# Attention's softmax tiles: scaled by GpSimd and turned three steps behind their score, through four buffers

## The chip, the cores and the metric
One core of a Trainium2 chip runs the whole program. The metric is device time in microseconds, the median of several executions. TensorE (PE) multiplies, VectorE (DVE) and ScalarE (ACT) read its results from PSUM, GpSimd (POOL) works on SBUF only, SyncE (SP) issues the DMAs. TensorE's clock is granted at 1.2 or 2.4 GHz.

## The reference
Two layers of a diffusion backbone over 256 latent and 256 context tokens, width 1024, in float32. Each layer has latent attention (16 heads) beside Fourier mixing, gates and an output projection, then a dense SwiGLU (layer 0) or top-2-of-8 experts (layer 1). The change touches the attention alone:

```python
def attend(qn, qr, kn, kr, v):
    s = jnp.einsum('bqhd,bkhd->bhqk', qn, kn) + jnp.einsum('bqhr,bkr->bhqk', qr, kr)
    p = jax.nn.softmax(s.astype(jnp.float32) * SM_SCALE, axis=-1).astype(v.dtype)
    return jnp.einsum('bhqk,bkhd->bqhd', p, v)
```

Latent queries see all 512 keys, context queries the 256 context keys. Layer 1 (the last) has latent queries only.

## The kernel before
Attention works on tiles: 128 queries of one head, with 256 keys (context) or 512 keys (latent). Four tiles (two heads by two blocks of queries) are a unit, whose result is one product with the values. Heads come in four groups of four. Layer 0 has 64 tiles, 16 to a group, where units of 256 and of 512 keys take turns; layer 1 has 32 tiles of 512 keys, 8 to a group.

The steps of a tile are: score on TensorE into PSUM (`score`, L1106); VectorE's maximum over the keys (`top_score`, L2288, reduction at L2291); ScalarE's exponential into one of three buffers of `reg_p`, with the row's sum (`exp`, L1806); VectorE's reciprocal of the sum (`inverse`, L2295); GpSimd's product of the identity with that reciprocal, a diagonal matrix of 128x128, into `p_inv` (L2758); the turn (`turn`, L1119), which multiplies each 128x128 block of exponentials by the diagonal on TensorE, so that the block comes out transposed and divided by its sum; ScalarE's copy of the turned tile to `p_t` (`turned`, L1816); and, once four tiles are there, the product with the values (`pv`, L1129) and VectorE's copy of its result (`values`, step "take"). Every matmul is issued by a helper at L842. A float32 product is two records of the trace (two passes), a transpose through `pe.transpose` is one; such transposes occur in the kernel before in `turn_tile` (L933), for normalised tokens.

The order is written out by `merged_plan` (L310): one list of steps, which each engine walks through in order, taking the steps that concern it. Step i holds the score of tile i, the norm (reciprocal and diagonal) of tile i-1, the turn of tile i-2, pv at i%4==2, and take at i%4==3. The next group's eight fills (queries and keys of its heads, values) are spread among the tiles of a group: one after each tile in layer 1, one after every second in layer 0. Fills 0, 1, 2 are products for the queries, 3 and 5 for the keys, 6 and 7 for the values; fill 4 is the permutation for rope: GpSimd multiplies by the cosines (L2750), VectorE by the sines, and VectorE then adds the two in four instructions (L2284), which wait for GpSimd. The copies out of a fill are ScalarE's and VectorE's. The first score of a group waits for all its fills, and the first copies of a fill that overwrite a buffer wait for the pv that read it.

At the end of a layer's attention the first weight chunks of the merge are split in two parts already: ScalarE's part (`split_hi`, L1638) is tied to the turn of the 12th, 8th and 4th last tile, those of VectorE (L2082) and GpSimd (L2733) to the norm of the 9th, 5th and last. The merge begins once the last pv has been copied.

Of the kernel before, what the change touches and what calls it, by code (L numbers as in the profile page):

```python
# [29 lines left out]
P = 128  # L30
# [279 lines left out]
def merged_plan(l):  # L310

    streams = (0, 1) if l == 0 else (1,)
    tiles, units = [], []
    for g in range(4):  # L320
        for pair in range(2):
            for s in streams:
                u = len(units)
                units.append((g, pair, s))
                tiles += [(u, g, 2 * pair + h, h, s, qt) for h in range(2) for qt in range(2)]
    per_group = len(tiles) // 4
    plan = [("fill", 0, i) for i in range(8)]
    for i in range(len(tiles) + 4):
        if i < len(tiles):
            plan.append(("score", i))  # L330
        if 1 <= i <= len(tiles):
            plan.append(("norm", i - 1))
        if 2 <= i < len(tiles) + 2:
            plan.append(("turn", i - 2))
        if i >= 6 and i % 4 == 2:
            plan.append(("pv", i // 4 - 1))
        if i >= 7 and i % 4 == 3:
            plan.append(("take", i // 4 - 1))

        g, at = divmod(i, per_group)  # L340
        if g < 3:
            step = per_group // 8
            if at % step == step - 1:
                plan.append(("fill", g + 1, at // step))
    return plan, tiles, units


def build(nc, w, out):
    ctx = ExitStack()
    with ctx:  # L350
# [35 lines left out]
        stat = ctx.enter_context(nc.sbuf_tensor("stat", [P, 80], F32))  # L386
        p_inv = ctx.enter_context(nc.sbuf_tensor("p_inv", [P, 3, P], F32))
        bn = stat[:, 0:12].rearrange("p (a b) -> p a b", a=2)
# [3 lines left out]
        s_top, s_neg, s_sum, s_inv = (stat[:, 28 + 4 * i:32 + 4 * i] for i in range(4))  # L392
        c_sigm = stat[:, 48:48 + 2 * KD]
        psum = ctx.enter_context(nc.psum_tensor("psum", [P, 8, 512], F32))

# [23 lines left out]
        a_t = reg_q[:, 0:FT * NTOK].rearrange("p (f n) -> p f n", f=FT)  # L419

        v_sb = reg_v[:, :].rearrange("p (b k n) -> p b k n", b=2, k=4)
        ln_rows = reg_v[:, :].rearrange("p (a n) -> p a n", a=2)
# [412 lines left out]
        def _(pe):  # L835
# [228 lines left out]
            def attention(l):  # L1064
# [54 lines left out]
                def turn(c):  # L1119
# [5 lines left out]
                    for k in range(nt):  # L1125
                        mm(psum[:, 4 + c % 2, k * P:(k + 1) * P], reg_p[:, c % 3, k * P:(k + 1) * P], p_inv[:, c % 3, :],
                           start=True, stop=True, sig=t_mm if k == nt - 1 else None)

# [480 lines left out]
        def _(act):  # L1609
# [129 lines left out]
            for l in range(DEPTH):  # L1739
# [66 lines left out]
                def exp(c):  # L1806
                    s = tiles[c][4]
                    nk = CTX if s == 0 else NTOK
                    act.wait_ge(s_max, 64 * l + c + 1)
                    if c >= 3:  # L1810
                        act.wait_ge(t_mm, 64 * l + c - 2)
                    act.activation(reg_p[:, c % 3, 0:nk], psum[:, 2 + c % 2, 0:nk], ACT.Exp,
                                   bias=s_neg[:, c % 4:c % 4 + 1], scale=SM_SCALE,
# [912 lines left out]
        def _(pool):  # L2726
# [9 lines left out]
            for l in range(DEPTH):  # L2736
# [7 lines left out]
                for step in plan:  # L2744
# [7 lines left out]
                    elif step[0] == "norm":  # L2752
                        c = step[1]
                        pool.wait_ge(s_rec, 64 * l + c + 1)
                        if c >= 3:

                            pool.wait_ge(t_mm, 64 * l + c - 2)
                        pool.tensor_scalar(p_inv[:, c % 3, :], ident, s_inv[:, c % 4:c % 4 + 1],  # L2758
                                           1.0, ALU.mult, ALU.mult).then_inc(s_nrm, 1)
                        if len(tiles) - c in (9, 5, 1):  # L2760
                            split_lo(q_m + 2 - (len(tiles) - c) // 4)
# [120 lines left out]
```

## Time and profile before

| | us |
|---|---|
| median of 3 runs | 2295.16 (2291.82 to 2299.52) |
| the profiled execution's own time | 2293.47 |
| its span in the profile | 2291.6 |
| TensorE busy, share of the span | 92% |
| VectorE, ScalarE, GpSimd | 43%, 33%, 25% |

Layer 0's attention runs from about 149 to 314 us of the span, layer 1's from about 1018 to 1124. In a row of the timeline the columns are start, length, engine, line, operation, what it writes and reads, shapes and count; brackets hold the idle time ahead of it and what ended it. PE is TensorE's matmuls, PEld its weight loads. Matmuls are pipelined: each record is longer than the time that it holds the engine, which is seen from the start of the next.

### The profile page before, as it was taken

The numbers are of one execution on the slowest core, as the hardware profiler recorded it, in microseconds if no ns is written. First come the engines' busy times: TensorE is split into PE (matmuls) and PEld (weight loads), VectorE is DVE, ScalarE is ACT, GpSimd is POOL, SyncE is SP. The second block draws the span as 40 slices with busy tenths as digits, with TensorE's granted clock in tenths as the row PEclk, the third lists the DMA queues.
The fourth block names the chain that finished last, engine by engine and source line by source line (L and its number), as shares of the span: only waits on it lengthen the run. The fifth ranks groups of instructions, "written<-read, shape, count | busy, mean of one in ns | idle before, by whom it ended". The sixth has DMA issues, their size and how long they took to land.

```text
span 2291.6 us, 34062 instructions
## 1 busy us (share of the span) xinstructions
PE 2102.9 (92%) x13509; PEld 1468.3 (64%) x13509; DVE 975.8 (43%) x1458; ACT 749.6 (33%) x999; POOL 577.7 (25%) x346
## 2 busy tenths in 40 slices
PE   6999989997999999989888499999999999999886
PEld 3455567776877778856677366666565666666564
DVE  2235432268222336744325643333444333355455
ACT  2034542234121234234533132323332323234442
POOL 0001122251122234111235013333213333223341
PEclk8999999999999999999999699999999999999997
DMA  7310114552354445411176168999978999979993
GB/s 275 97 42 20 37 37 149 186 180 92 113 182 165 140 136 192 136 42 37 58 251 206 36 281 357 403 402 417 381 282 340 390 406 421 383 325 410 421 420 140
DMA packets 158819, 514.91 MB, mean 225 GB/s; under 512 B 8492, under 2 KB 72108, under 8 KB 115524
## 3 DMA queue, kind: packets, MB, share of 16 engines
q1 hardware_dynamic: 158660, 512.69, 58.9%
q8 instruction: 112, 1.84, 0.3%
q14 instruction: 47, 0.39, 0.0%
HBM read 511.61 MB, written 1.05 MB: 224 GB/s over the span
## 4 chain that ended last, share of the span: by engine, by line
PE 66%; issue 16%; DVE 6%; POOL 6%; DMA 4%; ACT 2%; SPq 0%; POOLq 0%; DVEq 0%; ACTq 0%
PE psum L842 65%; POOL w_lo L2781 3%; POOL p_inv L2758 2%; DMA ring<-in_w_mod 1%; DVE w_lo L2082 1%; ACT w_hi L1638 1%; DMA ring<-in_w_out 1%; DMA ring<-in_w_in 1%; DMA ring<-in_w_ao 1%; DMA e_ring<-in_experts 0%; PE psum L1537 0%; POOL h_t L2766 0%; PE psum L933 0%; POOL w_lo L2733 0%; POOL reg_r L2750 0%
## 5 line engine op out<-in xcount | busy, mean ns | idle before, releaser
L2781 POOL TENSOR_TENSOR w_lo<-e_ring,w_hi 128x512 fp32r<-128x512 f32 x92 | 216.4, 2354 | 529.3 <-PE psum L842 335.5
L2733 POOL TENSOR_TENSOR w_lo<-ring,w_hi 128x512 fp32r<-128x512 f32 (+1 forms) x88 | 201.2, 2288 | 548.8 <-ACT w_hi L1638 548.6
L842 PE MATMUL psum<-e_ring,reg_q 128*32 128x128 f32 (+3 forms) x4272 | 303.6, 333 | 12.4 <-DVE reg_q L2650 3.3
L2082 DVE TENSOR_TENSOR w_lo<-ring,w_hi 128x1536 fp32r<-128x1536 f32 (+1 forms) x88 | 162.5, 1852 | 328.9 <-ACT w_hi L1638 328.8
L1638 ACT ACTIVATE w_hi<-ring 128x2048 fp32r<-128x2048 f32 (+1 forms) x88 | 160.9, 1834 | 345.0 <-DMA ring<-in_w_in 81.0
L842 PEld LDWEIGHTS psum<-e_ring,reg_q 128*32 128x32 f32 (+1 forms) x4272 | 182.4, 120 | 118.3 <-issue 66.1
L2082 DVE TENSOR_TENSOR w_lo<-e_ring,w_hi 128x1536 fp32r<-128x1536 f32 x92 | 171.7, 1870 | 159.6 <-PE psum L842 137.1
L1986 ACT ACTIVATE w_hi<-e_ring 128x2048 fp32r<-128x2048 f32 x92 | 175.7, 1912 | 176.7 <-DMA e_ring<-in_experts 175.6
L842 PE MATMUL psum<-h_hi,w_hi 128*128 128x512 f32 (+1 forms) x400 | 149.4, 374 | 11.3 <-issue 9.4
L842 PE MATMUL psum<-h_lo,w_hi 128*128 128x512 f32 (+1 forms) x400 | 147.1, 368 | 0.0
L842 PE MATMUL psum<-h_hi,w_lo 128*128 128x512 f32 (+1 forms) x400 | 147.0, 367 | 0.0
L842 PE MATMUL psum<-e_more,reg_q 128*64 128x256 f32 (+3 forms) x1328 | 140.4, 401 | 0.0
L842 PE MATMUL psum<-reg_q 96*128 96x512 f32 (+4 forms) x300 | 124.8, 542 | 16.0 <-ACT reg_v L1803 7.4
L842 PE MATMUL psum<-w_hi,xg_hi 128*128 128x512 f32 x336 | 135.1, 402 | 3.9 <-ACT w_hi L1986 3.9
L842 PE MATMUL psum<-w_hi,xg_lo 128*128 128x512 f32 x336 | 132.1, 393 | 0.0
L2781 POOL TENSOR_TENSOR w_lo_more<-e_more,w_hi 128x512 fp32r<-128x512 f32 x34 | 77.7, 2285 | 177.8 <-PE psum L842 154.3
L842 PEld LDWEIGHTS psum<-p_inv,reg_p 128*128 128x128 f32 x640 | 83.3, 191 | 60.3 <-POOL p_inv L2758 41.1
L1986 ACT ACTIVATE w_hi<-e_more 128x2048 fp32r<-128x2048 f32 x34 | 65.1, 1914 | 152.1 <-DMA e_more<-in_experts 131.5
L842 PE MATMUL psum<-p_inv,reg_p 128*128 128x128 f32 x640 | 90.8, 280 | 17.2 <-POOL p_inv L2758 16.9
L2758 POOL TENSOR_SCALAR p_inv<-const,stat 128x128 f32<-128x128 f32 x96 | 44.5, 463 | 224.3 <-DVE stat L2297 224.3
L2291 DVE TENSOR_REDUCE stat<-psum 128x1 f32<-128x512 f32 (+1 forms) x96 | 57.8, 602 | 99.2 <-PE psum L842 98.7
L842 PEld LDWEIGHTS psum<-e_more,reg_q 128*64 128x64 f32 (+1 forms) x1328 | 61.5, 122 | 56.8 <-issue 39.2
(310 smaller groups left out, 3801.9 us busy)
## 6 DMA issues: line engine op xcount, KB each, us to landing
e_ring<-in_experts SPq DMA_DIRECT2D x240, 1024.0 KB, 9.7
e_more<-in_experts SPq DMA_DIRECT2D x96, 1024.0 KB, 9.5
ring<-in_w_mod SPq DMA_DIRECT2D x48, 1024.0 KB, 7.9
ring<-in_w_in SPq DMA_DIRECT2D x22, 1024.0 KB, 5.3
ring<-in_w_ff_down SPq DMA_DIRECT2D x22, 1024.0 KB, 5.0
ring<-in_w_out SPq DMA_DIRECT2D x12, 1024.0 KB, 5.1
ring<-in_w_ff_gate SPq DMA_DIRECT2D x11, 1024.0 KB, 5.4
ring<-in_w_ff_up SPq DMA_DIRECT2D x11, 1024.0 KB, 5.5
```

Of the source, the lines that this page charges most:

```text
L842: ins = pe.matmul(o, lhs, rhs, start=start, stop=stop, **kw)
L1638: act.activation(w_hi[:, q % HIS, 0:size], ring[:, n % SLOTS, 0:size], ACT.Copy).then_inc(hi_ok, 1)
L1986: act.activation(w_hi[:, (n_split + t) % HIS, :], e_slot[slot], ACT.Copy).then_inc(hi_ok, 1)
L2082: return dve.tensor_tensor(dst, src, hi.bitcast(F32), ALU.subtract)
L2291: link(dve.reduce_max(s_top[:, c % 4:c % 4 + 1], psum[:, 2 + c % 2, 0:nk], AX.X))
L2733: pool.tensor_tensor(w_lo[:, n % SLOTS, a:size], ring[:, n % SLOTS, a:size], w_hi[:, q % HIS, a:size].bitcast(F32), ALU.subtract).then_inc ...
L2758: pool.tensor_scalar(p_inv[:, c % 3, :], ident, s_inv[:, c % 4:c % 4 + 1], 1.0, ALU.mult, ALU.mult).then_inc(s_nrm, 1)
L2781: pool.tensor_tensor(lo_slot[slot][:, LO_DVE:SLOT], e_slot[slot][:, LO_DVE:SLOT], w_hi[:, (n_split + t) % HIS, LO_DVE:SLOT].bitcast(F32), ...
```

## The change
`reg_p`'s three buffers and a fourth, `p_last`, form `p_buf`. GpSimd no longer writes a diagonal: it multiplies the exponentials of a tile (128x512 or 128x256) in place by the reciprocals. The turn is a transpose against the identity, and comes three steps after its score. Pv and take move one step with it, the plan is one step longer, and in layer 1 fills 1 to 6 come one step later (no fill after the second tile of a group, two after the last). In layer 0 the fills stay in their places.

```diff
-    for i in range(len(tiles) + 4):
+    for i in range(len(tiles) + 5):
...
-        if 2 <= i < len(tiles) + 2:
-            plan.append(("turn", i - 2))
-        if i >= 6 and i % 4 == 2:
+        if 3 <= i < len(tiles) + 3:
+            plan.append(("turn", i - 3))
+        if i >= 7 and i % 4 == 3:
             plan.append(("pv", i // 4 - 1))
-        if i >= 7 and i % 4 == 3:
-            plan.append(("take", i // 4 - 1))
+        if i >= 8 and i % 4 == 0:
+            plan.append(("take", i // 4 - 2))
...
-            if at % step == step - 1:
-                plan.append(("fill", g + 1, at // step))
+            for j in range(8):
+                if at == (2 * j + 1 if step == 2 else j + (0 < j < 7)):
+                    plan.append(("fill", g + 1, j))
...
-        p_inv = ctx.enter_context(nc.sbuf_tensor("p_inv", [P, 3, P], F32))
+        p_last = ctx.enter_context(nc.sbuf_tensor("p_last", [P, 512], F32))
...
+        p_buf = [reg_p[:, 0, :], reg_p[:, 1, :], reg_p[:, 2, :], p_last[:, :]]
...
-                        mm(psum[:, 4 + c % 2, k * P:(k + 1) * P], reg_p[:, c % 3, k * P:(k + 1) * P], p_inv[:, c % 3, :],
-                           start=True, stop=True, sig=t_mm if k == nt - 1 else None)
+                        ins = pe.transpose(psum[:, 4 + c % 2, k * P:(k + 1) * P], p_buf[c % 4][:, k * P:(k + 1) * P],
+                                           ident)
+                    ins.then_inc(t_mm, 1)
...
-                    if c >= 3:
-                        act.wait_ge(t_mm, 64 * l + c - 2)
-                    act.activation(reg_p[:, c % 3, 0:nk], psum[:, 2 + c % 2, 0:nk], ACT.Exp,
+                    if c >= 4:
+                        act.wait_ge(t_mm, 64 * l + c - 3)
+                    act.activation(p_buf[c % 4][:, 0:nk], psum[:, 2 + c % 2, 0:nk], ACT.Exp,
...
                         pool.wait_ge(s_rec, 64 * l + c + 1)
-                        if c >= 3:
-
-                            pool.wait_ge(t_mm, 64 * l + c - 2)
-                        pool.tensor_scalar(p_inv[:, c % 3, :], ident, s_inv[:, c % 4:c % 4 + 1],
+                        pool.tensor_scalar(p_buf[c % 4][:, 0:nk], p_buf[c % 4][:, 0:nk], s_inv[:, c % 4:c % 4 + 1],
                                            1.0, ALU.mult, ALU.mult).then_inc(s_nrm, 1)
```

## Rows read from the trace of the kernel before

**Rows 1.** The page: the chain that ended last, by line.
```profile
PE psum L842 65%; POOL w_lo L2781 3%; POOL p_inv L2758 2%; DMA ring<-in_w_mod 1%; DVE w_lo L2082 1%; ACT w_hi L1638 1%; DMA ring<-in_w_out 1%; DMA ring<-in_w_in 1%; DMA ring<-in_w_ao 1%; DMA e_ring<-in_experts 0%; PE psum L1537 0%; POOL h_t L2766 0%; PE psum L933 0%; POOL w_lo L2733 0%; POOL reg_r L2750 0%
```
**Rows 2.** The tile p_inv: ns min/median/max; then who waited (us, times).
```profile
L2758 POOL TENSOR_SCALAR p_inv<-const,stat x96: 366/374/1804, 152.3 to 1118.4; 128x128 f32<-128x128 f32 x96
...
  PE psum L842: 16.9, 25
```
**Rows 3.** Timeline of layer 1, second group, fill 4 and what follows.
```profile
1054.48 1.02 PE L842 MATMUL psum<-reg_q 96*128 96x512 f32 x2
...
1055.34 1.05 PE L842 MATMUL psum<-p_inv,reg_p 128*128 128x128 f32 x8
...
1055.54 0.69 DVE L2291 TENSOR_REDUCE stat<-psum 128x1 f32<-128x512 f32 x1 [0.17 <-PE psum L842]
...
1056.23 0.60 PE L842 MATMUL psum<-reg_r,const 128*128 128x256 f32 x2
...
1057.75 1.71 DVE L2284 TENSOR_TENSOR reg_q<-reg_r 32x256 f32<-32x256 f32 x4 [0.46 <-POOL reg_r L2750]
...
1059.49 0.69 DVE L2291 TENSOR_REDUCE stat<-psum 128x1 f32<-128x512 f32 x1
...
1060.40 0.69 ACT L1812 ACTIVATE reg_p<-psum,stat 128x512 f32<-128x512 f32 x1 [2.69 <-DVE stat L2292]
...
1060.97 1.16 PE L842 MATMUL psum<-p_inv,reg_p 128*128 128x128 f32 x8 [0.67 <-POOL p_inv L2758]
...
1061.08 0.59 ACT L1822 ACTIVATE reg_q<-psum 128x512 f32<-128x512 f32 x1
...
1062.06 1.95 PE L842 MATMUL psum<-reg_q,reg_v 128*64 128x256 f32 x16
```
**Rows 4.** Timeline, TensorE: first scores of the third and fourth group, layers 0, 1.
```profile
231.30 0.70 PE L842 MATMUL psum<-reg_q 96*128 96x256 f32 x2 [1.00 <-ACT reg_v L1803]
...
272.92 0.70 PE L842 MATMUL psum<-reg_q 96*128 96x256 f32 x2 [1.00 <-ACT reg_v L1803]
...
1041.44 1.13 PE L842 MATMUL psum<-reg_q 96*128 96x512 f32 x2 [1.00 <-ACT reg_v L1803]
...
1068.68 1.12 PE L842 MATMUL psum<-reg_q 96*128 96x512 f32 x2 [1.00 <-ACT reg_v L1803]
```
**Rows 5.** Timeline, TensorE's weight loads: transposes of a normalised tile.
```profile
532.79 1.02 PEld L933 LDWEIGHTS psum<-const,reg_q 128*128 128x128 f32 x8
```
**Rows 6.** Groups of GpSimd's instructions, 100 to 320 us: busy us, mean ns.
```profile
L2750 POOL TENSOR_TENSOR reg_r<-reg_r,const 128x512 f32<-128x512 f32 x4 | 5.1, 1266 | 22.2 <-ACT reg_r L1794 22.2
...
L2740 POOL COPY reg_q<-reg_r 32x512 f32<-32x512 f32 x4 | 3.1, 818 | 111.7 <-DVE reg_r L2252 111.7
```
**Rows 7.** Timeline of layer 0, third group, at fill 4.
```profile
256.80 2.78 DVE L2284 TENSOR_TENSOR reg_q<-reg_r 32x512 f32<-32x512 f32 x4
256.85 1.49 PEld L842 LDWEIGHTS psum<-reg_q,reg_v 128*64 128x64 f32 x16
...
260.82 0.71 PE L842 MATMUL psum<-p_inv,reg_p 128*128 128x128 f32 x4 [1.40 <-POOL p_inv L2758]
```
**Rows 8.** Timeline of the last groups: splits beside GpSimd, and the last pv.
```profile
297.98 1.74 DVE L2082 TENSOR_TENSOR w_lo<-ring,w_hi 128x1536 fp32r<-128x1536 f32 x1
...
298.15 1.80 POOL L2758 TENSOR_SCALAR p_inv<-const,stat 128x128 f32<-128x128 f32 x1 [1.20 <-DVE stat L2297]
...
310.54 3.56 PE L842 MATMUL psum<-reg_q,reg_v 128*64 128x256 f32 x16 [0.69 <-ACT reg_q L1822]
...
1114.64 1.91 ACT L1638 ACTIVATE w_hi<-ring 128x2048 fp32r<-128x2048 f32 x1
...
1122.09 1.95 PE L842 MATMUL psum<-reg_q,reg_v 128*64 128x256 f32 x16 [0.69 <-ACT reg_q L1822]
```
**Rows 9.** Ahead of attention: TensorE's timeline, then a window (busy us, PEclk, DMA share, GB/s).
```profile
145.88 2.80 PE L842 MATMUL psum<-ring,lat_kv 128*128 128x256 f32 x8 [2.83 <-DVE reg_q L2284]
...
150.00:153.00 3.00, 3.00 (x7) 1.70 (x6) 1.23 (x5) 1.75 (x5) 0.38 (x1) 0.50 0.00 0
```

## Prediction: what bounds it, the change part by part, rivals and chances
> **What bounds the kernel now.** I read the chain of work that ended last first, because it names the lines that cost time at the end: matmuls hold 65% of it, and GpSimd's diagonal (p_inv, L2758) 2% [rows 1], about 46 us of the span. The change touches only attention, so I then asked the tile p_inv who waits for it: TensorE stood idle for 16.9 us, 25 times, until a diagonal was there [rows 2]. Ahead of each such stop the modelled end of the last matmul hides another 0.17 us (1.02 us of a record, 0.86 to the next [rows 3]), so the true loss is some 21 us. Then I took the timeline of one stretch of layer 1 [rows 3] to see which engine is late. A score of 512 columns holds TensorE for 0.86 us (1054.48 to 1055.34), a turn of four tiles by the diagonal 0.89 us (1055.34 to 1056.23). The reduction starts 1.06 us after the score, the exponential 0.91 us after the reduction, and ScalarE's next instruction 0.68 us after that; so a score may follow the second one ahead of it by some 2.7 us, 1.35 us a tile, less than the 1.75 us that score and turn take. Only where VectorE is held up does TensorE wait: the four rope additions (L2284, 1.71 us) push the reduction to 1059.49, and with it the reciprocal, the diagonal and the turn at 1060.97, which waited 0.67 us. In layer 0 the additions are 2.78 us long and the turn waits 1.40 us [rows 7]. Last I took the group of heads as a whole: from its first score to the next group's it is 27.24 us in layer 1 (8 tiles) and 41.62 us in layer 0 (16 tiles) [rows 4]. Each such score waits 1.00 us for the last copy of a fill.
>
> **The turn itself.** The nearest row is the transposes of normalised tiles against the same identity, L933: eight weight loads in 1.02 us, 0.13 us each [rows 5], so four take 0.51 us and two 0.26 us, against 0.89 and 0.45. That frees 0.38 us on each of 64 tiles and 0.19 us on 32, 30 us of TensorE at most.
>
> **GpSimd's scaling.** It grows from 128x128 (median 374 ns [rows 2]) to 128x512 or 128x256. No row has this form. Below: the copy of 32x512, one input, 818 ns; above: the product of 128x512 with two inputs, 1266 ns [rows 6]; still lower, if only elements beyond a fixed part count, some 0.6 us (an estimate). I take 0.8 us, as the copy also reads one input of 512 columns, and 0.5 us for 256. Four buffers and a turn one step later hide it nearly everywhere: a tile lasts 2.4 to 3.4 us [rows 4], and the turn has one whole step more. It shows in one place: at fill 4 GpSimd scales first and then does rope's product, on which VectorE's additions wait; they start about 0.45 us later. The scaling is also held up by VectorE: beside a VectorE subtraction of 1.74 us the diagonal took 1.80 us instead of 0.37 [rows 8]. In order the rope additions come after it, so only the three splits at a layer's end meet it. The Trainium skill (GPSIMD Engine Reference, Elementwise side-by-side cycle accounting) says that a body of at most two operations runs at 1.03 cycles an element; with its 1.2 GHz that is an estimate of 0.44 us plus dispatch, and by it the sum would be about 2 us better. The trace's nearest rows stand above that.
>
> **A new wait, the pv behind its copy.** Pv moves one step with the turns, and the first score of every fourth step with it. Its last turned tile is copied out by ScalarE in the step before, behind that step's exponential. In layer 1, fill 4 moves a step later too, so the additions lie just ahead of the reduction whose exponential stands ahead of that copy. Counting from the start of fill 4: GpSimd scales (0.8), then rope's product (1.27 us for 512 columns [rows 6], for the 256 of this layer an estimated 0.7), additions from 2.35 to 4.1; reduction to exponential 0.91, then 0.68, then copy 0.6, so pv can start at about 6.35. TensorE reaches it after fill 4 (0.43), two scores, two turns and fill 5: 0.43+1.72+1.02+0.86 = 4.0. So it waits 2.35 us, where the turn waited 0.7 to 0.84 before. In layer 0 fill 4 stays in its step, and pv, which before ran beside the additions (256.85, not waiting at all [rows 7] since only the turn behind it did), now waits for them: additions end 5.1 us after fill 4 starts, reduction to exponential 0.65 (256 columns), then 0.47, copy 0.6: pv at 6.95; TensorE is there at 2.46. That is 4.5 us of waiting against 1.7. The other three pv of a layer-0 group lose the fill that hid their copy and wait about 0.8, 0.6 and 0.6 us.
>
> **The sum, a group at a time.** Layer 1 before: scores 6.9, turns 7.1, two pv 3.8, fills seven times 0.86 and 0.43, 6.4; 24.2 of 27.24 us [rows 3, 4]. After: turns 4.1, so 21.2, plus the wait at pv 2.35 and at the group's end 0.9: 24.4, less by 2.8. The first group has one pv and one turn less and gives 2.2. Layer 0 before: scores 10.3, turns 10.7, pv 5.8, fills 9.4, 36.2 of 41.62. After: turns 6.2, so 31.7, plus 4.5, 2.0 and 0.9: 39.1, less by 2.5 or 2.6. The last groups have no fills. There the turns wait about 0.5 us a tile on the diagonal, which goes, and a latency bound takes its place. ScalarE's split (1.91 us [rows 8]) is tied to the turn's place and comes one step later, ahead of VectorE's split, which still comes with the norm: both then delay the next tile, and at the very end the last split stands ahead of three copies. On the other side the last pv but one now covers the last score's chain. Step by step I get 33.7 us in place of 37.6 to the last pv in layer 0 (310.54), and 22.2 in place of 26.2 in layer 1 (1122.09). Together: layer 0 3 x 2.6 + 3.9 = 11.7; layer 1 2.2 + 2 x 2.8 + 4.0 = 11.8; 23.5 us.
>
> **The clock.** After 2.83 us without work TensorE's granted clock fell to 0.50 (1.2 GHz), with its work already back [rows 9]. In layer 0 the last pv ran in 3.56 us, in layer 1 in 1.95 [rows 8]; one fall thus cost 1.6 us. A wait of 4.5 us in each of three groups of layer 0 is longer than that of rows 9, so I count three falls at 1.6, 4.8 us. That is a bound from below; a fall over work twice as long costs twice that, some 3.4 us, the bound from above. The waits of 2.35 us in layer 1 I leave at full clock. What follows attention starts earlier as a whole: the weights of merge are fetched as slots are freed, so nothing there holds back the gain.
>
> Forecast: 23.5 - 4.8 = 18.7 us less. Against the profiled execution (2293.47, span 2291.6) 2274.8, against the median of runs (2295.16) 2276.5; I say 2275.
>
> **Rivals.** (a) The old waits vanish and no new one comes, because ScalarE's copy is not in the way as I reckon: the turns' 30 us and most of 21 us of waiting are gained, some 45 us, 2249. For it speaks that the copy itself is only 0.59 us [rows 3]; against it the fixed order in which ScalarE takes it. Chance 0.13. (b) GpSimd's scaling takes 1.8 us for 512 columns, as the one held up by VectorE did [rows 8]: the additions come 1.0 us later in layer 1 and 0.5 in layer 0, each tail 2 us, 3 + 1.5 + 4 = 8.5 in all, and of 18.7 us 10 stay, 2284. Its two-input product of 1.27 us speaks against. Chance 0.12. (c) The slower one: TensorE's clock. If turns by transpose and the waits at pv leave too little work for full clock, it falls at each pv of the groups, 24 in all, of which I take 14 that wait 0.6 us or more behind no fill; at 3.4 us each that is 48 us against 23.5: 2318. It decides from seven such falls on. Against it: with waits of 1.4 us and turns of the old kind the clock stayed up. The Trainium skill (TensorE: Matmul & The Clock Gate, Part 4: PE-mode transpose) says that transposes don't count as work for the clock. By it a group of layer 1 would keep only 17 of 24 us of counted work; no stretch of this trace has transposes for long. Chance 0.08. (d) The change does not do what it says: in this place an f32 transpose costs the two passes of a product. Then the turns' 28 us are missing from the 23.5 and the time is about 2298. The eight records of L933 where eight products leave sixteen speak against. Chance 0.05.
>
> **Range and chances.** My forecast has 0.62. A measurement here tells 0.3% (7 us) from no change. Faster by more: 0.62, 0.13 and over half of (b), 0.82; within: the rest of (b) and some of (d), 0.09; slower: 0.09. Range: GpSimd at 0.6 us and one clock fall fewer down, half of (a): 2256; GpSimd near 2 us, falls of 3.4 us: 2288.
>
> **What would show it.** Turns of four at 0.5 us; scaling at 0.8 and 0.5 us; no wait of TensorE on L2758 outside the last groups; pv waiting for the copy L1822 by 4.5 us after the additions in layer 0 and 2.3 in layer 1; groups of 39 and 24.4 us; granted clock below 1 in layer 0. Wrong if pv does not wait, if the scaling exceeds 1.3 us, or if the clock falls elsewhere.

## The result, and the profile after

| | before | after |
|---|---|---|
| median of 20 runs, us | 2294.68 (2286.59 to 2299.52) | 2288.61 (2281.29 to 2295.14) |
| ratio, 95% interval | | 0.9973 (0.9963 to 0.9984) |
| profiled execution, us | 2293.47 | 2292.12 |
| its span, us | 2291.6 | 2290.1 |

The change gains 6 us, 0.27%. The forecast was 19 us less. Most of the steps that I had priced in attention show in the profile near their price; most of what attention gained is given back in a place that the change never touches.

The page of the kernel after: busy times, packets of the instruction queue, and the chain of work that ended last by line (it answers to [rows 1]; lines after the first hunks stand 1 to 3 higher than before).
```profile
PE 2073.0 (91%) x13189; PEld 1434.6 (63%) x13189; DVE 973.9 (43%) x1458; ACT 746.8 (33%) x999; POOL 600.6 (26%) x346
...
q8 instruction: 109, 1.79, 0.3%
...
PE psum L844 69%; POOL w_lo L2782 3%; DMA e_ring<-in_experts 2%; DMA ring<-in_w_mod 1%; DVE w_lo L2085 1%; ACT w_hi L1641 1%; DMA ring<-in_w_out 1%; DVE reg_q L2287 1%; DVE stat L2294 1%; PE psum L1128 1%; ACT reg_q L1825 0%; DMA ring<-in_w_in 0%; DMA ring<-in_w_ao 0%; PE psum L1540 0%; POOL h_t L2767 0%
```
GpSimd's 2% for the diagonal have left the chain, ScalarE's turned copy (L1825) and the rope additions (L2287) have entered it. The instruction queue moved 109 packets of 16 KB of code; before it moved 112. That looked like nothing; but where such a block of code begins turned out to matter.

To see where the time went I cut both spans at the same pieces of work: the first score of layer 0, the first product of merge, the first score of layer 1, the first product of merge, the first product of the experts, and their last. Windows of the kernel before; the columns are the stretch, its length, busy time and count of PE, PEld, DVE, ACT, POOL, then the mean granted clock, DMA share, GB/s.
```profile
149.37:315.85 166.48, 150.32 (x782) 95.07 (x783) 80.03 (x240) 89.85 (x221) 35.59 (x70) 0.98 0.09 26
315.85:1018.39 702.54, 674.92 (x3146) 533.33 (x3146) 303.26 (x338) 205.72 (x223) 171.91 (x78) 0.98 0.43 141
1018.39:1125.25 106.86, 95.53 (x526) 63.82 (x527) 50.61 (x136) 57.86 (x125) 21.99 (x38) 1.00 0.13 40
1125.25:1330.99 205.74, 152.92 (x1021) 131.73 (x1021) 91.42 (x178) 60.93 (x82) 49.59 (x25) 0.86 0.51 176
1330.99:2237.34 906.35, 871.91 (x7400) 561.14 (x7400) 375.74 (x451) 295.41 (x286) 286.99 (x122) 0.99 0.93 377
```
The same windows of the kernel after:
```profile
150.27:310.33 160.06, 128.59 (x591) 72.47 (x591) 79.08 (x240) 88.00 (x221) 49.40 (x70) 0.95 0.09 27
310.33:1016.24 705.91, 677.22 (x3147) 535.54 (x3147) 303.27 (x338) 205.55 (x223) 171.81 (x78) 0.98 0.42 140
1016.24:1112.96 96.72, 82.28 (x398) 48.56 (x399) 50.45 (x136) 57.69 (x125) 32.26 (x38) 0.98 0.14 44
1112.96:1319.34 206.38, 154.14 (x1021) 132.87 (x1021) 91.19 (x178) 61.02 (x82) 49.58 (x25) 0.86 0.51 176
1319.34:2237.16 917.82, 874.97 (x7400) 562.86 (x7400) 375.23 (x451) 294.87 (x286) 285.91 (x122) 0.98 0.92 372
```
Layer 0's attention gained 6.4 us, layer 1's 10.1, together 16.6 of the 18.7 forecast. The experts lost 11.5, with the same 7400 records of matmuls. The middle (702.5 and 705.9) moves by some 3 us from one profile of the same kernel to the next (705.0 in a second profile of the kernel before), and layer 0's attention too (162.7 there, 163.3 in a second profile of the kernel after); the experts' phase moved by 1.4 at most (907.7 and 917.0).

Within attention, first the turns and the scaling. Groups by form of the kernel after (busy us, mean ns, idle time ahead), then a turn of four tiles in TensorE's timeline and what follows it.
```profile
L2759 POOL TENSOR_SCALAR reg_p<-reg_p,stat 128x512 f32<-128x512 f32 x48 | 33.1, 691 | 65.2 <-DVE stat L2300 65.2
...
L1128 PEld LDWEIGHTS psum<-const,reg_p 128*128 128x128 f32 x240 | 30.3, 140 | 28.1 <-issue 25.0 <-POOL reg_p L2759 1.0
...
L2759 POOL TENSOR_SCALAR reg_p<-reg_p,stat 128x256 f32<-128x256 f32 x24 | 11.5, 478 | 34.0 <-DVE stat L2300 34.0
```
```profile
165.14 0.60 PE L1128 MATMUL psum<-const,reg_p 128*128 128x128 f32 x4
165.58 0.60 PE L844 MATMUL psum<-reg_q 96*128 96x256 f32 x2
```
The record of a weight load lasts 0.14 us, but the next instruction starts 0.44 us after a turn of four: a transpose holds TensorE 0.11 us. A turn of four by the diagonal held it 0.89 us [rows 3], so the transposes free some 36 us in all (an estimate: 0.45 us on 64 tiles, half of that on 32). The scaling takes 0.69 us for 512 columns and 0.48 for 256. Then the new wait in layer 0, at fill 4 of the second group (answers to [rows 7]), and the clock in two windows behind it:
```profile
208.60 1.27 POOL L2753 TENSOR_TENSOR reg_r<-reg_r,const 128x512 f32<-128x512 f32 x1
...
209.97 2.78 DVE L2287 TENSOR_TENSOR reg_q<-reg_r 32x512 f32<-32x512 f32 x4 [0.94 <-POOL reg_r L2753]
...
213.43 0.47 ACT L1815 ACTIVATE reg_p<-psum,stat 128x256 f32<-128x256 f32 x1 [4.32 <-DVE stat L2295]
...
213.89 0.59 ACT L1825 ACTIVATE reg_q<-psum 128x512 f32<-128x512 f32 x1
...
214.53 3.48 PE L844 MATMUL psum<-reg_q,reg_v 128*64 128x256 f32 x16 [4.70 <-ACT reg_q L1825]
```
```profile
215.00:218.00 3.00, 3.00 (x17) 1.48 (x13) 0.00 (x0) 0.21 (x1) 0.00 (x0) 0.55 0.02 5
218.00:221.00 3.00, 3.00 (x12) 1.46 (x11) 1.69 (x5) 0.71 (x2) 0.00 (x0) 1.00 0.00 0
```
Pv waits 4.70 us for the copy, which stands behind the exponential, the reduction and the additions; then the clock is at half speed and the pv takes 3.48 us instead of 1.95. And layer 1, TensorE's first scores of the third and fourth group and pvs (answers to [rows 4], whose two rows of layer 1 are the second and third group's, and to [rows 8]):
```profile
1058.82 1.95 PE L844 MATMUL psum<-reg_q,reg_v 128*64 128x256 f32 x16 [2.21 <-ACT reg_q L1825]
1063.38 1.12 PE L844 MATMUL psum<-reg_q 96*128 96x512 f32 x2 [0.69 <-ACT reg_v L1806]
...
1087.63 1.12 PE L844 MATMUL psum<-reg_q 96*128 96x512 f32 x2 [0.69 <-ACT reg_v L1806]
...
1109.80 1.95 PE L844 MATMUL psum<-reg_q,reg_v 128*64 128x256 f32 x16 [0.69 <-ACT reg_q L1825]
```
A group takes 24.25 us (1063.38 to 1087.63), the tail 22.17 (to 1109.80), and pv waits 2.21.

Now the experts. A loop works off pairs of jobs, each engine jumping back to its start. Timeline at that jump, before:
```profile
1682.52 1.20 PE L842 MATMUL psum<-w_lo_more,at_hi 128*128 128x512 f32 x4
...
1686.71 3.40 PE L842 MATMUL psum<-e_ring,reg_q 128*64 128x256 f32 x16 [2.99 <-issue]
```
and after, with the instruction queue from 1673 to 1683 us (packets, MB, share):
```profile
1672.16 1.20 PE L844 MATMUL psum<-w_lo_more,at_hi 128*128 128x512 f32 x4
...
1678.83 0.88 DVE L2595 TENSOR_SCALAR reg_q<-reg_q 128x128 f32<-128x128 f32 x4 [5.65 <-issue]
...
1682.52 2.83 PE L844 MATMUL psum<-e_ring,reg_q 128*64 128x256 f32 x12 [9.16 <-issue]
```
```profile
q8 instruction: 2, 0.03, 1.2%
```
Nobody releases TensorE there ("issue"): its matmuls stand 9.16 us where they stood 2.99. Behind it comes more time at the lower clock. A window of before, from the jump on, and one of after:
```profile
1683.00:1690.00 7.00, 4.01 (x20) 2.14 (x18) 1.48 (x7) 0.00 (x0) 0.00 (x0) 0.76 0.92 344
```
```profile
1680.00:1690.00 10.00, 7.48 (x45) 5.79 (x46) 4.55 (x6) 4.90 (x4) 2.85 (x1) 0.73 0.92 383
```
After, the clock was 0.66 over the 7 us ahead of that window too. By these means TensorE was at half clock for some 3.4 us before and some 10.2 us after (estimates). So 6.2 of the 11.5 us are the stop itself; the rest goes with the lower clock, over the whole phase 0.98 in place of 0.99, and was not taken apart further. The records of the instruction queue, 16 KB each, give the order: before, one block was fetched at 1683.62, and the loop's first instruction ran at 1686.40, its first weight load at 1686.68. After, a block was fetched at 1674.08, the loop's first instruction ran at 1676.50 and one more at 1676.61, then nothing; the fetch of a second block starts at 1679.86, and work began at 1682.49. It is as if the loop's head now stood two instructions ahead of the end of a block. The change makes 320 products of the turns (each two weight loads and two matmuls in the records) into 320 transposes (one of each), so 640 instructions ahead of that loop are gone and all code behind them moved. The Trainium skill (Runtime: NRT & Kernel Launch, Instruction fetch mechanics) says that instructions come in blocks of 16 KiB, 256 instructions, and that a taken branch to a block that isn't held must wait for its fetch. The trace agrees with the size, 16 KB a packet, and shows a wait of about 3 us at the jump even before the change. 640 is two and a half times 256, so the place of the head in its block moves by half a block.

### The profile page after: what moved, and what is told of

It is laid out like the page before. It is cut to its first block, busy times and chain, and to the rows that moved or that the text cites. A ratio compares the mean times of both kernels' runs of the same rounds, so it can differ in the third digit from the quotient of the medians.

```text
span 2290.1 us, 33330 instructions
## 1 busy us (share of the span) xinstructions
PE 2073.0 (91%) x13189; PEld 1434.6 (63%) x13189; DVE 973.9 (43%) x1458; ACT 746.8 (33%) x999; POOL 600.6 (26%) x346
## 4 chain that ended last, share of the span: by engine, by line
PE 71%; issue 9%; DVE 7%; DMA 5%; POOL 4%; ACT 3%; SPq 0%; DVEq 0%; POOLq 0%; ACTq 0%
PE psum L844 69%; POOL w_lo L2782 3%; DMA e_ring<-in_experts 2%; DMA ring<-in_w_mod 1%; DVE w_lo L2085 1%; ACT w_hi L1641 1%; DMA ring<-in_w_out 1%; DVE reg_q L2287 1%; DVE stat L2294 1%; PE psum L1128 1%; ACT reg_q L1825 0%; DMA ring<-in_w_in 0%; DMA ring<-in_w_ao 0%; PE psum L1540 0%; POOL h_t L2767 0%
## 5 line engine op out<-in xcount | busy, mean ns | idle before, releaser
L2736 POOL TENSOR_TENSOR w_lo<-ring,w_hi 128x512 fp32r<-128x512 f32 (+1 forms) x88 | 205.8, 2340 | 551.6 <-ACT w_hi L1641 551.6
L844 PE MATMUL psum<-g_hi,w_hi 128*128 128x512 f32 (+1 forms) x256 | 88.5, 346 | 9.4 <-issue 3.5
L844 PEld LDWEIGHTS psum<-h_hi,w_hi 128*128 128x128 f32 x400 | 77.8, 195 | 29.7 <-issue 15.5
L844 PE MATMUL psum<-h_t,ring 128*128 128x512 f32 (+2 forms) x256 | 93.1, 525 | 3.0 <-ACT h_t L1699 2.4
L844 PE MATMUL psum<-g_lo,w_hi 128*128 128x512 f32 (+1 forms) x256 | 87.4, 341 | 0.0
```

Of the source, the lines that this page charges most:

```text
L844: ins = pe.matmul(o, lhs, rhs, start=start, stop=stop, **kw)
L2736: pool.tensor_tensor(w_lo[:, n % SLOTS, a:size], ring[:, n % SLOTS, a:size], w_hi[:, q % HIS, a:size].bitcast(F32), ALU.subtract).then_inc ...
```

## The experiments

Eleven kernels, of 5 to 12 executions each. Medians, and ratios against the kernel before on the same chip, whose medians were 2294.11 (a, b, c), 2294.6 (d to g) and 2295.2 us (h, k, j), so that small differences between two groups of runs are best read from the ratios; in the last columns, from each profile, the two attentions and the experts' phase, cut as above (before: 166.5, 106.9, 906.4).

| kernel | median us | ratio (95%) | layer 0 | layer 1 | experts |
|---|---|---|---|---|---|
| a_before | 2295.11 | 1.0004 (0.9992 to 1.0017) | 162.7 | 106.8 | 907.7 |
| a_after | 2286.86 | 0.9960 (0.9945 to 0.9975) | 163.3 | 95.1 | 917.0 |
| b_two_behind | 2310.37 | 1.0063 (1.0043 to 1.0084) | 161.3 | 107.4 | 917.1 |
| c_diag_three | 2283.84 | 0.9950 (0.9930 to 0.9971) | 166.4 | 100.4 | 906.9 |
| d_head_start | 2280.07 | 0.9928 (0.9904 to 0.9953) | 160.4 | 95.1 | 910.7 |
| e_before_head_end | 2300.92 | 1.0029 (1.0010 to 1.0047) | 166.5 | 106.9 | 913.0 |
| f_pv_later | 2289.64 | 0.9971 (0.9953 to 0.9988) | 154.7 | 106.9 | 916.8 |
| g_pv_later_head | 2284.91 | 0.9952 (0.9935 to 0.9970) | 155.0 | 101.2 | 909.4 |
| h_product_turns | 2290.29 | 0.9981 (0.9966 to 0.9996) | 168.2 | 101.4 | 907.1 |
| k_later_product | 2289.64 | 0.9978 (0.9964 to 0.9992) | 157.1 | 108.7 | 909.2 |
| j_later_l0_head | 2269.72 | 0.9887 (0.9862 to 0.9912) | 154.9 | 99.9 | 906.4 |

**Both kernels again.**

> The kernel before, unchanged, timed against itself. In the two profiles at hand attention gains 16.5 us (6.4 in layer 0, 10.1 in layer 1), but 3.3 us of it are gone before layer 1's attention and 10.8 more in the experts' phase (906 us before, 918 after). Theory 1 (chance): the stages outside attention vary by several us from one execution to the next, and the profile of before fell on a short experts' phase; then this profile shows it nearer 912 to 918. Theory 2 (the change itself makes the later stages longer): this profile shows 906 again, within 2 us. Ratio 1.000 within 0.002.

> The changed kernel, unchanged. Theory 1: the experts' phase comes out anywhere from 906 to 918 us, attention again shorter by 16 to 17 us, ratio 0.997 or lower. Theory 2: again 918 within 2 us.

The control lies on the kernel before. Its layer 0 took 162.7 us in place of 166.5, with the clock at 1.00 in place of 0.98, so single clock falls make some 4 us between profiles. The kernel after repeats its median (2286.86) and, to a microsecond, the 917 of the experts: the second theory, in which the change itself makes the later stages longer. Attention doesn't repeat as well. In this pair of profiles layer 0 gained nothing (163.3 against 162.7, with the clock at 0.92 against 1.00) and layer 1 11.7 us, so attention gained 11.1 here and 16.6 in the first pair.

**Turns by transpose, but the plan of before.** The one edit against the kernel after is the old plan:
```diff
-        if 3 <= i < len(tiles) + 3:
-            plan.append(("turn", i - 3))
+        if 2 <= i < len(tiles) + 2:
+            plan.append(("turn", i - 2))
```
(pv, take and layer 1's fills go back with it.)

> Plain turns of tiles that GpSimd scaled, four buffers, but the plan of before: turn two steps behind the score, pv at the old place, fills at the old places. Theory A (my prediction's: pv in the changed plan waits for ScalarE's copy, which the fill used to hide): here pv does not wait, the turn does, for the scaling of 0.69 us; the 30 us of shorter turns stay less about 0.3 us more waiting a tile where it waited before, some 10 us; about 15 to 20 us less than before in attention, at least as good as the change. Rival B (the third step is what brings the gain): attention gains under 8 us.

It is slower than the kernel before, and layer 1 gained nothing at all, which I had not expected. Attention is 0.8 to 4.7 us shorter than in the two profiles of the kernel before: rival B (under 8 us) was right. The median, 2310.37, is more than the phases explain: two executions took about 2301 us, the profiled one (2302.70) among them, and four about 2311, of which no trace was kept. TensorE's waits in its layer-1 attention (us, times, longest):
```profile
PE psum L1127 <- POOL reg_p L2758: 9.3, 9, 1.9
PE psum L843 <- ACT reg_v L1805: 5.0, 4, 1.5
PE psum L1127 <- POOL p_last L2758: 4.9, 3, 2.0
```
TensorE comes sooner to a turn whose scaling is 0.3 us longer than the diagonal was: 14.2 us of waits on GpSimd stand where the kernel before had 6.2 in this stretch, and the clock is 0.95 in place of 1.00. So the third step, with the moved fills, is part of the gain: without it the transposes bring nothing in layer 1. What the moved fills alone bring was not tried.

**Diagonals, but the new plan and four buffers.** Against the kernel after:
```diff
-                        ins = pe.transpose(psum[:, 4 + c % 2, k * P:(k + 1) * P], p_buf[c % 4][:, k * P:(k + 1) * P],
-                                           ident)
-                    ins.then_inc(t_mm, 1)
+                        mm(psum[:, 4 + c % 2, k * P:(k + 1) * P], p_buf[c % 4][:, k * P:(k + 1) * P], p_inv[:, c % 4, :],
+                           start=True, stop=True, sig=t_mm if k == nt - 1 else None)
```
and GpSimd writes the diagonal as before.

> The plan of the change (three behind, four buffers, fills moved) with the diagonal products of before. Theory A: the old waits for GpSimd (21 us) go, but the waits of pv come (some 20 us, less where the longer turn hides the copy, 0.4 us each), so attention is within 5 us of before. Rival B: it gains 10 us or more by itself.

This kernel, with nothing of the transposes, has a lower median than the whole change. Its attention is 2.7 to 6.5 us shorter than before, nearer to theory A (within 5) than to its rival (10 or more), though the median fell by 10.3. Its layer 1 has 6.4 us of the 10 to 12; its experts' phase is that of the kernel before. Of all kernels so far the experts took 906 to 908 us where the turns are products (program of full length) and 917 where they are transposes, whatever the plan. That made a clean question: transposes, time of arrival, or the place of the code.

**The loop's place, both ways.** In the kernel after, and with 239 in place of 0 in the kernel before:
```diff
-            with pe.Fori(0, twos) as g:
+            with nc.Fori(0, twos, engines=[pe.engine], head_slot={pe.engine: 0}) as g:
```
The number is the slot, of 256 in an instruction block, at which the loop's first instruction is put. The computation is the same; TensorE's records show one more branch ahead of the loop.

> The changed kernel, in which the first instruction of TensorE's loop over pairs of jobs is put at the start of an instruction block (one alignment ahead of the loop; the computation is the same). Theory 'placement': the changed kernel lost some 10 us in the experts' phase (from the first expert matmul to the last 917.9 us against 906.3 before), because its program is 640 instructions shorter on TensorE and the loop's first instruction now lies near the end of an instruction block, so that the jump back waits for two fetches in turn. Then this kernel needs about 907 us there, the idle stretch of 9.2 us at the jump back falls to about 3 us, and the whole is 2278 us, 0.993 of the kernel before. Rival 'time': the loss comes from the transposes or from the earlier arrival at that phase; then it stays at 917 us and 2288 us in all.

> The kernel before, with one edit: the first instruction of TensorE's loop over pairs of jobs is put 17 instructions ahead of the end of a 256-instruction block. Nothing of attention is changed. Theory 'placement': the jump back costs two fetches in turn, the experts' phase grows from 906 to about 916 us and the whole to about 2304 us, 1.004 of the kernel before. Rival 'time': no change, 2295 us and 906 us.

Timeline at the jump in the changed kernel with the loop at a block's start:
```profile
1675.94 1.20 PE L844 MATMUL psum<-w_lo_more,at_hi 128*128 128x512 f32 x4
...
1680.48 1.98 PE L844 MATMUL psum<-e_ring,reg_q 128*64 128x256 f32 x8 [3.34 <-issue]
```
and in the kernel before with the loop 17 instructions ahead of a block's end:
```profile
1684.39 0.62 PEld L842 LDWEIGHTS psum<-e_ring,reg_q 128*64 128x64 f32 x7 [2.99 <-issue]
1684.42 1.05 PE L842 MATMUL psum<-e_ring,reg_q 128*64 128x256 f32 x7 [2.58 <-issue]
...
1690.43 1.97 PE L842 MATMUL psum<-e_ring,reg_q 128*64 128x256 f32 x8 [4.96 <-issue]
```
The stop falls from 9.16 to 3.34 us in the one; in the other a second stop of 4.96 us appears after exactly seven records of matmuls, which with their seven weight loads are 14 of the 17 instructions. The medians follow: 2280.07 against 2286.86 and 2288.61 for the kernel after, and 2300.92 against 2294.6 for the one before. Theory "placement" expected 2278 and 2304, its rival 2288 and 2295. So the place of the code is shown as the cause, in both directions, with attention untouched. All 13 profiles agree: the four with transposes and the loop left where it fell stop for some 5 to 6 us behind the first instructions of the loop, and so does the one moved there on purpose; the five with products and the three with the head at a block's start do not, whatever turns the tiles and whenever the phase begins. The sizes were less than the 10 us I gave it: by the medians 6.8 or 8.5 us in the one, 6.3 in the other. The experts' phase came down to 910.7 us, not to 907, in a profile that fell on the slowest of six executions (2289.96 us).

**Pv one step later.** Against the kernel after:
```diff
-        if i >= 7 and i % 4 == 3:
-            plan.append(("pv", i // 4 - 1))
-        if i >= 8 and i % 4 == 0:
+        if i >= 8 and i % 4 == 0:
+            plan.append(("pv", i // 4 - 2))
+        if i >= 9 and i % 4 == 1:
             plan.append(("take", i // 4 - 2))
```

> The changed kernel with each pv, and the taking of its result, one step later; everything else as in the changed kernel. Theory 'copy': what layer 0 failed to gain is TensorE waiting in pv for ScalarE's turned copy (20.8 us in layer 0's attention, 7.3 us in layer 1's) and three clock falls after the longest of these; one step of slack removes most of it. Layer 0's attention 160 to about 145 us, layer 1's 97 to about 91 us, the whole some 18 us less than the changed kernel, 2270 us (0.989 of the kernel before), with its experts' phase still at about 917 us. Rival 'chain': the step itself is bound by the chain reduction, exponential, copy; then the wait only moves to the next score or turn and the whole is within 4 us of the changed kernel.

> Both edits: pv one step later, and the loop's first instruction at the start of an instruction block. By 'placement' and 'copy' together about 2260 us, 0.985 of the kernel before; by 'placement' alone 2278; by 'copy' alone 2270; by the two rivals 2288.

Layer 0's attention and layer 1's, of the first of the two (windows as above):
```profile
149.26:303.97 154.71, 132.73 (x591) 74.60 (x591) 80.31 (x240) 87.36 (x221) 49.49 (x70) 0.91 0.09 28
...
1011.15:1118.09 106.94, 90.04 (x399) 51.35 (x399) 50.55 (x136) 57.46 (x125) 32.50 (x38) 0.90 0.13 40
```
The wait for the copy is nearly gone in layer 0 (0.7 us ahead of a pv, where it was 20.8 ahead of all), but 13.0 us of waiting for an exponential stand in its place (L1815, 7 times, up to 3.1 us), ahead of the next score: the chain behind the additions is late for whoever comes next. So each theory had a part of it: 5 to 8 us gained, not 15. Layer 1 lost all it had won in the one kernel and over half in the other, 95 to 97 us becoming 106.9 and 101.2. Nothing in the whole was left: 2289.64 is within the 4 us of the rival "chain", and the second kernel, at 2284.91 us, met none of its four numbers and was no faster than the loop's place alone. In layer 0 the clock is about what it was, 0.91 in both where the kernel after has 0.95 and 0.92. In layer 1 it is 0.90 and 0.97, where the kernel after has 0.98 and 1.00. In the first of the two it fell behind a stretch in which TensorE had been busy for 13.70 of 14 us, and then the same place in the second kernel:
```profile
1011.00:1025.00 14.00, 13.70 (x50) 7.92 (x51) 8.42 (x24) 8.77 (x21) 4.15 (x6) 1.00 0.25 75
1025.00:1039.00 14.00, 11.31 (x42) 6.18 (x41) 4.00 (x12) 5.59 (x13) 2.07 (x3) 0.76 0.25 74
```
```profile
1022.46:1036.46 14.00, 11.30 (x57) 7.07 (x56) 6.15 (x19) 7.73 (x19) 3.47 (x5) 1.00 0.25 76
```
The waits in the second window are short, on copies of fills, 1.53 and 1.06 us. The kernel before had waits of 1.0 us on such copies [rows 4], and its clock stayed up in layer 1. The second kernel has the same order, the same transposes and the same two waits there, and its clock stayed at 1.00: what decides between the two is not in these rows.

**Products with the identity in place of transposes,** in the kernel after and in the one with the later pv:
```diff
-                        ins = pe.transpose(psum[:, 4 + c % 2, k * P:(k + 1) * P], p_buf[c % 4][:, k * P:(k + 1) * P],
-                                           ident)
+                        mm(psum[:, 4 + c % 2, k * P:(k + 1) * P], p_buf[c % 4][:, k * P:(k + 1) * P], ident,
+                           start=True, stop=True, sig=t_mm if k == nt - 1 else None)
```

> The changed kernel with one edit: the turn is a product of the scaled tile with the identity instead of a transpose; plan, buffers and GpSimd's scaling stay. TensorE's program has its old length again, so the loop of the experts' phase lies where it lay before. A turn of four tiles should take 0.89 us instead of 0.51, 28 us more of TensorE's time in attention. Theory 'latency': from the changed kernel's transposes only part of that is left, as TensorE waits for the chain in layer 0 anyhow: layer 0's attention some 3 to 6 us longer than the changed kernel's 160 to 163 us, about 166 as in the kernel with diagonals three behind; layer 1's about 100 us; the experts' phase at 907 us; 2284 us in all (0.995 of the kernel before). Theory 'clock' (transposes hold the clock less than products do): the stretches at half clock in layer 0 are fewer than the changed kernel's five (20.5 us of them), and the time comes to 2280 us or less. Rival 'throughput': all 28 us come back and the whole is 2306 us.

> The kernel with pv one step later, and turns that are products with the identity instead of transposes. With transposes that kernel had stretches at half clock in layer 1's attention (3 of 6.8 us each beside the first) with TensorE busy 13.7 of 14 us ahead of the first of them, and layer 1's attention took 107 us. Theory 'clock': it was the transposes that let the clock fall there. Then with products layer 1 has none of the three, its attention takes about 100 us in spite of 9.7 us more turning, and layer 0 (34 us at half clock with transposes) loses most of its own; the experts' phase is at 907, the whole about 2275 us. Rival 'waits': the clock falls because of the short waits at the fills' copies, whatever turns the tiles; then the falls are as many as with transposes, layer 1 takes 110 us or more and the whole is about 2290 us.

The first answers what the transposes alone bring. By the profiles their undoing costs 8.1 us in layer 0 and 4.7 in layer 1 (168.2 and 101.4, against 160.1 and 96.7), about a third of the some 36 us of turning that come back, and returns 10.8 in the experts. (Against the second profile of the kernel after, 163.3 and 95.1, it is 4.9 and 6.3.) "Latency" was right in kind, with attention a little slower than its 166 and 100; by the medians (2290.29, expected 2284) the undoing costs some 1.7 to 3.4 us in all. "Throughput", at 2306, is out. So is "clock", at 2280 or less: with products layer 0 ran at a mean clock of 0.94, with transposes at 0.95 and 0.92. The attentions of the second, then the stretch of its layer 1 at which the clock had fallen in one of the kernels with transposes:
```profile
149.65:306.71 157.06, 143.64 (x782) 96.41 (x783) 80.11 (x240) 87.69 (x221) 49.57 (x70) 0.99 0.09 28
...
1008.02:1116.67 108.65, 97.18 (x526) 65.38 (x527) 50.71 (x136) 57.65 (x125) 32.50 (x38) 0.97 0.13 40
```
```profile
1025.00:1039.00 14.00, 12.45 (x70) 8.53 (x70) 4.04 (x14) 7.42 (x18) 2.89 (x5) 1.00 0.26 75
```
In layer 0 the clock is 0.99 where the same plan with transposes has 0.91, in all three kernels that had it. But more than the kind of turn differs: as the turns last longer, the score behind the additions waits 1.97 us for its exponential, where it waited 3.11 with transposes. In layer 1 it is 0.97, against 0.90 in one kernel with transposes and 0.97 in the other. The Trainium skill (TensorE: Matmul & The Clock Gate, Part 4: PE-mode transpose) says that a transpose doesn't count as busy in the same way. Layer 0 fits that, but these runs do not separate it from the shorter waits, and in the plan of the change products did not bring a higher clock. The time did not follow as I had expected (2275): 2289.64 is what the rival "waits" gave (2290). What the clock gave back, the longer turns took, 157 us for 155 in layer 0. And layer 1 took 108.7 us, 7.3 more than with products and the pv in its place. TensorE's waits there, without the one of the merge behind them, are 10.8 us against 6.5, and one fall of the clock (0.76 over 14 us) costs some 3.4 more (an estimate). The largest new wait is ahead of the last group's first score:
```profile
1084.09 1.91 ACT L1640 ACTIVATE w_hi<-ring 128x2048 fp32r<-128x2048 f32 x1
1085.89 1.08 ACT L1805 ACTIVATE reg_v<-psum 128x512 f32<-128x512 f32 x2
...
1087.02 2.07 PE L844 MATMUL psum<-reg_q 96*128 96x512 f32 x2 [2.85 <-ACT reg_v L1805]
```
ScalarE splits a weight chunk of merge ahead of the last fill's copy. It does so with the pv in its place too, but there TensorE has the pv to run meanwhile and waits 0.69 us.

**Later pv in layer 0 alone, and the loop in its place.**
```diff
+    late = 1 if l == 0 else 0
-    for i in range(len(tiles) + 5):
+    for i in range(len(tiles) + 5 + late):
...
-        if i >= 7 and i % 4 == 3:
-            plan.append(("pv", i // 4 - 1))
-        if i >= 8 and i % 4 == 0:
-            plan.append(("take", i // 4 - 2))
+        if i >= 7 + late and (i - late) % 4 == 3:
+            plan.append(("pv", (i - late) // 4 - 1))
+        if i >= 8 + late and (i - late) % 4 == 0:
+            plan.append(("take", (i - late) // 4 - 2))
```

> The changed kernel with pv one step later in layer 0 alone (layer 1 as in the changed kernel) and the experts' loop at the start of an instruction block. From the parts measured one by one: layer 0's attention 155 us (160.4 with the loop's place alone), layer 1's 95 to 97, the experts' phase 910: about 5 us less than with the loop's place alone, 2275 us, 0.991 of the kernel before. If layer 1's loss with the later pv came through layer 0's shift in time and not through its own order, layer 1 takes 101 us or more and the whole is 2281 us.

```profile
150.07:304.99 154.92, 132.91 (x591) 74.61 (x591) 80.07 (x240) 87.50 (x221) 49.80 (x70) 0.91 0.09 28
...
1007.73:1107.64 99.91, 85.45 (x398) 50.02 (x399) 50.48 (x136) 57.88 (x125) 32.38 (x38) 0.95 0.14 43
...
1313.92:2220.32 906.40, 872.19 (x7400) 561.06 (x7400) 374.29 (x451) 295.63 (x286) 289.51 (x122) 0.99 0.93 376
```
2269.72 us, 0.9887 of the kernel before: the lowest of all, some 10 us below the kernel with the loop's place alone, though the two come from different sets of six executions each and the intervals overlap (0.9862 to 0.9912, 0.9904 to 0.9953). Layer 0 kept its 155 us; layer 1, with the order of the changed kernel, took 99.9 with a few falls of the clock, between my two cases; the experts came to 906.4. That the later pv in layer 0 brought the 10 us is not shown: by the profiles the two attentions together take 254.8 us, and 255.5 with the loop's place alone.

## Why the prediction missed

Expected: 18.7 us less. Measured: 6.1 by the medians of 20 runs, 7.3 by the later set.

**The turn** (0.51 us for four tiles): 0.44. I had divided the length of a row of weight loads, which is longer than they hold the engine. **GpSimd's scaling** (0.8 and 0.5 us): 0.69 and 0.48, so the four buffers hide it as said; b_two_behind shows what it costs where they don't. The 256 more columns cost 213 ns (691 less 478), so some 0.26 us belong to every instruction (an estimate from these two rows). The Trainium skill (GPSIMD Engine Reference, Elementwise side-by-side cycle accounting) gave 1.03 cycles an element, which at 1.2 GHz is an estimate of 0.22 us for 256 columns; that slope the trace bears out. **The new wait at pv** (4.5 us in layer 0, 2.35 in layer 1): 4.70 and 2.21, and 0.5 to 0.7 at the others. The order of ScalarE's queue, counted row by row, gave it. **A group** (39.1 us in layer 0, with 1.6 for the clock 40.7; 24.4 in layer 1): 40.9 (186.96 to 227.85 us) and 24.25. In layer 1 this is partly luck: the turns took 3.5 us and not 4.1, and what I had priced at 17.1 us (scores, pv and fills) took about 17.5. **Layer 1's tail** (22.2): 22.17. **Layer 0's tail** (33.7): 36.9. Here a step was wrong. TensorE waited 4.8 us in five places for an exponential, where I had the last pv but one covering that chain, and the clock fell at 289 us once more, to a pv of 3.58 us; I had counted three falls and none in the tail. **The clock**: three falls at the long waits in the groups of layer 0, as said, with pvs of 3.4 to 3.5 us in place of 1.95. In the second profile they lasted longer, the pvs took 3.68 us and a group 41.6. And in layer 1, left at full clock, the first wait of 2.21 us was followed by a pv of 3.19 us in one of the two profiles.

By layers the forecast was 6.9 us (11.7 less 4.8) and 11.8. The first two profiles give 6.4 and 10.1, 2.1 short in sum. In layer 0 that is luck: the first group gained 3.6 us (40.3 to 36.7), as the kernel before had begun it at the lower clock in that profile, and so made up for most of the tail's 3.2. The second pair gives none and 11.7.

**The step that failed** is the sentence "What follows attention starts earlier as a whole … nothing there holds back the gain". I had looked at transfers and at buffers for what could hold it back, and not at the code itself. Shorter turns are fewer instructions, and every instruction of TensorE behind them moved; the head of the experts' loop came to lie at a block's end, which cost a stop of 9.2 us in place of 3.0, and more of lower clock behind it: 917 to 918 us of experts in place of 906 to 908. Putting the loop at a block's start brought the kernel after from 2286.9 or 2288.6 to 2280.07, 14.5 us below the kernel before; moving it to a block's end cost the kernel before 6.3 us. With that term the forecast would have stood at about 2283, and some 4 us were still missing: the tail and the clock falls of attention. The trace of before had the hint: a stop of 3 us on TensorE with nobody to release it, at a jump, beside one instruction packet.

Of the rivals, none is what happened. (a) fell with the pv's waits, (b) with 0.69 us, (d) with single weight loads. (c) asked for 14 falls of the clock at pvs of the groups; the first profile has three of them in layer 0 and one in layer 1. Whether TensorE's clock falls sooner with transposes than with products stays open, as the experiment with products in the later plan changed the waits as well.

## What to carry to other kernels

A jump back to code that has to be fetched again stops the engine, here for 3 us or for 9, and how long depends on where the loop's first instruction lies in its block; an edit far ahead of it can move that, so look at the jump in both traces, and fix the loop's place, before an edit is judged. Ahead of a forecast, count the instructions that a change takes out or puts in, not only their time. An engine's written order moves a late chain rather than removing it: when one step is put off, ask who stands next in line for the same chain.

## What the runs showed of the hardware beyond that

After the jump to the loop's head, the block with the head came first, and the fetch of the next one started only 3.0 to 3.9 us after the loop's first instruction had run, in all 13 profiles; where TensorE ran out of the first block before that, it stood some 5 to 6 us. One plan, with the same transposes and the same waits of 1.53 and 1.06 us in the same place, kept TensorE's clock at 1.00 there in one kernel and had it at 0.76 in another. And two thirds of the TensorE time that the transposes saved was no time of the kernel: some 36 us less of turning shortened attention by 11 to 13.
